# Transposes of gated rows placed between the gates of the first output pass, output buffers reordered, and per-tile waits of the output blocks, in an 8-core hybrid encoder layer

## What was changed

The planner sorts what is left of the transposes once the base work and the gates of the attention branch are out. An `oa` or `rb` whose block ends at or before row 1088, the first row of tile 3, is postponed: it is put, two at a time, ahead of gate 2 and of gate 4 of the first pass. What still can't be put after the two first gate_in, with no other work left, goes behind the first gate. A `squares`, `gated_b` or `gated_a` that is still due is emitted at once then, where the planner's clock was moved on to its time before.

By the planner's own clock, the list from ro(16) on becomes: ro(16), gate_in(0,3), oa(9), squares(2,3), oa(10), gate_in(0,4), gated_b(16), gated_a(2,3), gate(0,3), rb(16), gate_in(1,3), gate(0,4), gate_in(1,4), oa(8), oa(5), gate(1,3), gate_in(2,3), gate(1,4), gate_in(2,4), oa(6), oa(7), gate(2,3), and so on as before.

The buffers `u1` and `tgb` change places. ACT's first gate waits for the last silu (DVE's reading of `tanh`, block 16) and no longer for obT(16) and the last gated_a; DVE's first gate waits for the last gated_a. Each output block waits for `mT` of feature block 7 of the last tile that it touches itself.

```diff
@@ class Plan: __init__
         self.nbank = {"p": 0, "f": 0, "c": 0}
+        self.postponed = []
+        self.behind_gate = []
@@ Plan.middle
+        first_of_b = OUT_TILES[self.PASSES[0][0][0]][0]
         while base or floats or later or gates:
+            if not base and not gates:
+                for f in [f for f in floats if sum(blk_info(f[1])) <= first_of_b]:
+                    floats.remove(f)
+                    self.postponed.append(f)
             if not put_next(0.1):
                 if first_gates and not base and not gates:
                     (fb, t), i = first_gates.pop(0)
                     self.add("gate_in", fb, t, i)
                     self.clock["pe"] += 3.4
+                elif not base and not gates:
+                    if later:
+                        emit(min(later, key=ready))
+                    else:
+                        self.behind_gate, floats = floats, []
@@ Plan.output
             for _ in range(8 * len(tiles)):
+                if n > 1 and n % 2 == 0:
+                    for f in self.postponed[:2]:
+                        self.add(*f, self.bank("f"))
+                    del self.postponed[:2]
                 self.add("gate", *order[n], n % 2)
+                if n == 0:
+                    for f in self.behind_gate:
+                        self.add(*f, self.bank("f"))
                 n += 1
@@ _write_program
     tga = [ar2.take(512, F32) for _ in range(2)]
+    u1 = [ar2.take(512, F32) for _ in range(2)]
     tgb = [ar2.take(512, F32) for _ in range(2)]
-    u1 = [ar2.take(512, F32) for _ in range(2)]
@@ tensor_program, out
-            need("mT", 7, 2 if b in BLOCKS_A else 4)
+            need("mT", 7, max(t for t, (start, _) in enumerate(OUT_TILES) if start < c0 + nt))
@@ scalar_program, gate
             if state["gate"] == 1:
-                e.wait_ge(*at("obT", 16))
-                e.wait_ge(*at("gated_a", normed_order[-1]))
+                e.wait_ge(*at(silu_key[tanh_order[-1][0]], tanh_order[-1][1]))
@@ vector_program, gate
+            if state["gate"] == 1:
+                e.wait_ge(*at("gated_a", normed_order[-1]))
```

## The program it belongs to

```python
def layer_output(x, oa, ob, za, zb, ga, gb, subln_g, lam_init, w_oa, w_ob, w_out):
    B, T = x.shape[0], x.shape[1]
    oa = (rmsnorm(oa, subln_g) * (1.0 - lam_init)).reshape(B, T, W_A) * jax.nn.silu(za)
    ob = rmsnorm(ob).reshape(B, T, W_B) * jax.nn.silu(zb)
    m = ga * (oa @ w_oa) + gb * (ob @ w_ob)
    return x + m @ w_out
```

## The kernel as it stood

| what | value |
|---|---|
| time, median of 3 runs | 768.13 us (764.6 to 862.87) |
| the profiled execution's own time | 765.09 us |
| its span, slowest core (core 3) | 763.5 us |
| spans of the 8 cores | 757.5 to 763.5 us |
| mean granted clock of the cores | 0.981 to 0.984 |

### One profiled run, no edit

The page is one execution under the profiler, slowest core; times in us unless marked ns, Lnnn a source line. Parts: engine busy times, 40 slices in busy tenths (PEclk is TensorE's granted clock), DMA queues, the critical chain, the costliest instruction groups (busy, mean ns, idle before and its releaser), DMA issues.

```text
span 763.5 us, 16954 instructions; the slowest of 8 cores (757.5 to 763.5 us)
## 1 busy us (share of the span) xinstructions
PE 684.7 (90%) x5366; PEld 388.2 (51%) x5366; DVE 351.5 (46%) x984; ACT 377.6 (49%) x736; POOL 236.5 (31%) x609
## 2 busy tenths in 40 slices
PE   2879999898898898899999798887999999999897
PEld 1335554455565455556655465553444445666543
DVE  2476776244636264555645645453222233222323
ACT  3375675676657477667767566743222201333200
POOL 2064545514425142333512323343122201222200
PEclk9999999999999999999999999999999999999999
DMA  8847995885042250404401100009910067000057
GB/s 192 168 130 189 232 245 150 124 129 57 9 49 34 24 57 2 57 8 52 53 6 33 32 3 1 2 8 162 198 34 1 0 196 232 1 1 1 1 176 251
DMA packets 43414, 63.00 MB, mean 83 GB/s; under 512 B 19520, under 2 KB 25792, under 8 KB 42560
## 3 DMA queue, kind: packets, MB, share of 16 engines
q0 software_dynamic: 26592, 25.33, 24.6%
q1 hardware_dynamic: 16736, 36.60, 14.7%
HBM read 69.29 MB, written 17.83 MB: 114 GB/s over the span
## 4 chain that ended last, share of the span: by engine, by line
PE 71%; DVE 7%; issue 6%; DMA 6%; ACT 4%; POOL 4%; DVEq 0%; POOLq 0%; ACTq 0%; SPq 0%
PE psall L761 13%; PE psall L781 12%; PE psall L1034 8%; PE psall L1013 7%; PE psall L1019 7%; PE psall L884 6%; PE psall L1045 5%; PE psall L844 4%; PE psall L923 2%; DMA KVQ<-x_p 2%; DMA WB<-w_in 2%; ACT TMP L1141 2%; DMA WA<-w_in 2%; PE psall L826 1%; DVE TMP L1477 1%
## 5 line engine op out<-in xcount | busy, mean ns | idle before, releaser
L1141 ACT ACTIVATE TMP<-psall,consts 128x768 bf16<-128x768 f32 (+2 forms) x204 | 160.4, 830 | 54.2 <-PE psall L826 25.5
L781 PE MATMUL psall<-WA,XNT 128*128 128x512 bf16 (+1 forms) x408 | 97.0, 392 | 9.8 <-DVE XNT L1271 5.4
L761 PE MATMUL psall<-WB,XNT 128*128 128x512 bf16 (+1 forms) x408 | 99.7, 388 | 4.4 <-DVE WA L1427 1.5
L1526 DVE SCALAR_TENSOR_TENSOR TMP<-TMP,psall 128x512 f32<-128x512 f32 (+2 forms) x80 | 47.4, 594 | 117.1 <-PE psall L1034 61.5
L884 PE MATMUL psall<-KVQ,TMP 128*128 128x129 bf16 x1088 | 87.4, 223 | 14.6 <-DVE TMP L1477 13.1
L1736 POOL TENSOR_TENSOR KVQ<-TMP 128x512 bf16<-128x512 f32 (+2 forms) x40 | 43.1, 1078 | 152.9 <-DVE TMP L1526 152.9
L884 PEld LDWEIGHTS psall<-KVQ,TMP 128*128 128x128 bf16 x1088 | 67.3, 99 | 38.0 <-issue 32.9
L1211 ACT ACTIVATE TMP<-psall,consts 128x512 f32<-128x512 f32 (+2 forms) x40 | 24.6, 614 | 112.8 <-PE psall L1013 82.3
L781 PEld LDWEIGHTS psall<-WA,XNT 128*128 128x128 bf16 (+1 forms) x408 | 39.5, 101 | 57.2 <-issue 17.3
L1045 PE MATMUL psall<-WA,KVQ 128*128 128x512 bf16 (+1 forms) x272 | 60.8, 386 | 2.2 <-POOL KVQ L1736 2.0
L761 PEld LDWEIGHTS psall<-WB,XNT 128*128 128x128 bf16 (+1 forms) x408 | 38.4, 100 | 44.6 <-issue 9.8
(11 more groups left out here) (158 smaller groups left out, 1095.8 us busy)
## 6 DMA issues: line engine op xcount, KB each, us to landing
KVQ<-x_p SPq DMA_DIRECT2D x16, 512.0 KB, 5.2
OAB<-x_p SPq DMA_DIRECT2D x12, 512.0 KB, 8.9
y_p<-KVQ SPq DMA_DIRECT2D x24, 256.0 KB, 3.7
k_p<-TMP SPq DMA_DIRECT2D x16, 256.0 KB, 3.2
v_p<-TMP SPq DMA_DIRECT2D x16, 256.0 KB, 6.4
WB<-w_in POOLq DMA_DIRECT2D x16, 256.0 KB, 7.9
WA<-ck POOLq DMA_DIRECT2D x8, 512.0 KB, 7.3
WA<-cv POOLq DMA_DIRECT2D x32, 128.0 KB, 7.1
```

Of the source, the lines that this page charges most:

```text
L761: ins = e.matmul(banks[bk][0:nt, :], lhsT=XNT[:, kc_, c0:c0 + nt], rhs=Wt[:, kc_, :], start=(kc_ == 0), stop=(kc_ == 7))
L781: ins = e.matmul(banks[bk][0:nt, :], lhsT=XNT[:, c, c0:c0 + nt], rhs=Wt[:, c, :], start=(c == 0), stop=(c == 7))
L1141: ins = e.activation(out=p[:, 0:768].rearrange("p (c n) -> p c n", c=2)[:, :, c0:nq], in_=two[:, :, c0:nq], func=AF.Exp, bias=btab[:, col: ...
L1526: e.scalar_tensor_tensor(out=u[i][:, 0:n], in0=th[i][:, 0:n], scalar=1.0, in1=banks[4 * half + 2 + m][:, 0:n], op0=ALU.add, op1=ALU.mult). ...
```

## Timing with the edit

Change in run time: -1.4%.

The changed kernel takes 756.16 us in the median (754.69 to 758.17, 4 runs), the kernel before 767.02 us (4 runs). The ratio of the two is 0.9861 with a 95% interval of 0.9836 to 0.9886: 1.4% faster, where I had said 755.5 us and 1.3%. One of the four runs of the kernel before, at 862.87 us, fell in a slower state of the chip that some executions of any 8-core kernel show, and the ratio leaves it out; the other three took 764.6 to 768.13 us. The profiled execution took 756.57 us, with a span of 755.0 us on core 5, the slowest.

The account below looks back on a forecast made before the run. PE, busy 90% of the span, was taken as the bound, so time could come only from its gaps and low-clock matmuls. Savings of 5.6 + 4.0 = 9.6 us took 765.09 to 755.5 us, range 753 to 759 (chance 0.70).

Parts of the forecast that it names:

- Part 1: Stitch between middle stage and first gates: moved transposes save 6.50 us to gate_in(2,3), 5.6 us after 0.88 comes back.
- both short waits: PE in the new stitch: 0.33 us for obT(16) inside gate(0,4), 0.43 us for ACT's tanh ahead of gate_in(2,3).
- The second pair of transposes: oa(6) and oa(7) ahead of gate(2,3): 0.45 us of transposes plus 0.43 us of waiting, 0.88 us given back.
- The gap ahead of the first pass's output blocks: PE's idle 0.19 us ahead of block 9, waiting for the last sum: 0.15 us saved.
- Part 2: u1 and tgb exchange places: 0 us, within 0.1 us either way per first-pass multiplication; ACT's tanh come 8 us earlier.
- part 3: Output blocks wait for their own tiles: 0.15 + 2.05 us of gaps and 1.79 us of low clock saved, 4.0 us.
- the ring of loads: Residual loads at the end, 5.47, 5.66 and 5.33 us in the chain: moved with PE's first block, not shortened.
- rival B: End of second pass: DMAs bound the last blocks, so only the stitch gain and 0.15 us remain, 759.3 us; chance 0.06.
- Rival A: Clock falls all the same, costing 1.21 us in the stitch or 1.79 at the end: 756.7 to 758.5 us; chance 0.12.
- C: The 20 moved transposes run one after the other at 0.22 us each, 3.3 us more: 758.8 us; chance 0.04.
- D: Six gates from gate(0,3) to gate(2,4) and their gate_in run at half clock, 31 us more: 786.6 us; chance 0.02.
- E: Something unseen in the stitch stops PE until gated_a is written, gate(0,3) 4.7 us later: 760.2 us; chance 0.06.

Follow-up runs that it names:

- Experiments 8 and 9: Changed kernel with postponed transposes behind gates 2 and 4, not ahead: 757.26 us, ratio 0.9847; changed kernel with DVE's rb(16) copy ahead of the last gated_a: 757.78 us.
- experiment 1: Changed kernel with every output block waiting again for the sums of the last tile of its pass: 760.71 us, ratio to before 0.9888.
- only_tile_wait: Kernel before with only the output blocks' waits changed, each waiting for its own tiles: 765.53 us, ratio 0.9944.
- experiment 6: Changed kernel with u1 and tgb in their old places and ACT's first gate behind the last gated_a: 761.89 us, ratio 0.9930.
- experiment 10: Changed kernel with residuals of second-pass output blocks 2 to 5 and 8 in four buffers of their own, 2 to 5 loaded early: 755.64 us, ratio 0.9838.
- experiment 7: Changed kernel with each of the four postponed transpose groups issued five times in a row, 64 transposes more: 757.64 us.

## Afterwards

### Why the prediction was right, and where it was off

- Part 1, 6.50 us to gate_in(2,3), measured 6.29. The 19.99 us before were read too long: 542.33 is the start in the chain, which counts from the end of what went before, and in the timeline gate_in(2,3) starts at 542.17, as the 522.34 at the other end is the timeline's (`542.17 1.89 PE L1013 MATMUL psall<-XNT,WB 128*128 128x512 bf16 x8`). Like with like the sum gives 6.34, and core 3 gained 27.18 - 20.90 = 6.28. Each small step came as worked out: gate(0,3) right behind gate_in(0,4), no wait at rb(16), 0.39 us for obT(16) where I had 0.33, 0.41 for tanh where I had 0.43. On core 3, on which the sum was made, the stretch takes 20.90 us and I had 20.84 (514.99 to 535.83). Experiments 8 and 9 show that both short waits are what I named, ACT's and DVE's queue.
- The second pair of transposes, 0.88 us, came to 0.70 (183.59 - 182.89 in experiment 1): the group of 0.45 and a wait of 0.29 us and not 0.43 (in the trace of core 3, gate(2,3) at 544.51, the next gate_in at 546.53, 1.73 of it work).
- The gap ahead of the first pass's output blocks was taken as 0.15 us from its idle time of 0.19. The stretch to block 0 fell by 182.89 - 180.42 = 2.47 us on the six cores of only_tile_wait that took 180.42, and I had 0.15 + 2.05 = 2.20. Both rows count idle from the modelled end of a matmul, and the next one can start a little before that. From the last matmul's start to the first output block's start it is 0.51 us before and 0.15 after in the first pass, and 2.37 and 0.25 in the second (core 3 of before and after), so the gaps were worth 0.36 and 2.12 us.
- Part 2, nothing, with early tanh as its use: as predicted, and experiment 6 has the price of being without it, 5.1 us of stretch.
- The step that failed is the last one of part 3: "Without the gap I expect the clock to stay at 1.00 [...] 1.79 saved", and "the ring of loads is moved as a whole and not shortened". The first half is right in one direction only. Without the gap the clock never fell; with it, it fell on 19 of 32 cores. Where it falls it costs 1.68 us (33.03 - 31.35) and not 1.79, as the first 16 matmuls take 3.55 to 3.57 us at the full clock on cores with whole records and not 3.45; over all cores that is about 1.0 us. The trace of before, in which all 8 cores had it, was the worst case and I took it for the rule.
- Of the second half, the last stretch shrank by 1.02 us between the two traces, with PE 1.66 us quicker. By itself that is no measure of it, as that stretch differs by as much between traces of kernels with nothing different there. Taken by core over all traces with the old residual loads it is clearer: 37.93 us in the mean on the 19 cores with the low clock behind the gap, 36.53 on the 13 with the same gap and the full clock, 36.58 on the 56 of the kernels without the gap and nothing in its place. So about 1.4 of the 1.68 us reach the end in the mean. But the ring isn't moved as a whole: single cores take from 34.9 to 39.9 us, the chain holds between none and three residual loads by core where I had three, and with the loads issued early (experiment 10) the end follows PE on every core. This is what rival B had in view, but as a lag that scatters the end and not as a bound by the DMA engines.
- That the total came out near (9.6 predicted, 9.0 in the sum of stretches) is in part luck: 0.2 us too much in the stitch and 0.8 at the end stand against 0.3 too little for the gaps and 0.2 for the second pair.
- Rival A did not come: no clock fell in the stitch or at block 0 of the changed kernel on any of 16 cores. C is out by experiment 7; D and E by the timeline.

On the clock the Trainium skill ("TensorE: Matmul & The Clock Gate", Part 1) says that the hardware judges PE's activity in windows that run on by themselves, whatever the kernel does, so that the same kernel can meet them at another phase in another run. The runs agree with it: the gap of 2.05 us in one and the same kernel was followed by the low clock on 8 cores of one execution and on 4 of another. They show the scatter, not the reason for it.

On transposes the Trainium skill ("TensorE: Matmul & The Clock Gate", Part 4) has about 275 ns for one in a kernel. Here one lasts 219 ns and the next follows after 56; as a price per transpose in a row the measured 0.056 us decides, and the terms made with the prediction's 0.055 held.

### What to carry to other kernels

Where the engine that bounds the kernel waits at a seam between stages, sort what it does there by who needs it first: what no near consumer needs goes between later matmuls, where it costs only its own start-to-start time. Then look for what makes the early consumer wait all the same: here it was a buffer that shared memory with the last reader, and without moving it the new order kept 1.15 of 6.29 us. And read a gap together with the clock behind it, on all cores and in more than one trace, before counting the clock as a part of the gain.

### What the runs showed of the hardware that I had not expected

- Behind an idle stretch of 2.05 us, with PE fully busy before and after, TensorE's clock fell to 1.2 GHz on 19 of 32 cores, and cost 1.68 us each time. Behind 3.15 us it fell on all 24. At the start of the second pass it fell behind the one wait of 2.39 us and behind none of the seven of 0.66 to 1.45 us. Behind pauses of 0.2 to 0.4 us between long runs of matmuls it did not fall at these places in any trace.
- Residual loads of 512 KB into the buffer just used, with stores of the same size going out, set an end that varied by 3.6 us from core to core (35.3 to 38.9 in the changed kernel); with four of the seven issued ahead it varied by 0.5 us.
- Transposes of 128x128 bf16 in a row, 219 ns each, follow each other after 0.056 us, and 40 of them in a row (2.24 us) left the granted clock up on all 8 cores.
